# A decoder step on eight cores: cache copies issued by ScalarE, window scores in four column groups, splits and squares reordered

## The chip, the cores and the metric

The kernel runs on all 8 cores of one Trainium2 chip. The metric is device time in microseconds (us) of the slowest core, the lower the better. There is one launch and no exchange between the cores.

## The reference

One layer of a decoder is computed for 512 prompt tokens and for 8 sequences that each add 4 tokens to 2048 cached positions. Cut to what matters:

```python
a = rmsnorm(h, g_attn)
cq, ckv, kr, qs, ks, vs = split(a @ w_in)         # two groups of 8 heads
# group A: latent attention, keys and values decompressed from 256 latent columns
q = rmsnorm(cq) @ w_qb;  latent = rmsnorm(ckv);  k_nope, v = latent @ w_kvb
# group B: windows (128,1), (512,4), (2048,16), merged by their denominators
h = h + concat(rmsnorm(o_a), rmsnorm(o_b)) @ w_o
f = rmsnorm(h);  h = h + (silu(f @ w_gate) * (f @ w_up)) @ w_down
y = h + sigmoid(rmsnorm(h) @ w_ple_gate + b) * (p @ w_ple_proj)
```

Besides y the outputs hold the new latent, key and value rows, and the window buffers of each sequence: its cached keys and values without the first 4 rows, with the 4 new ones behind them. The shift of these buffers is a plain copy of 2044 rows of 512 floats for the keys and as many for the values, from one place in DRAM to another.

## The kernel before

**Work of a core.** Each core projects keys and latents of all 512 prompt tokens, owns 64 prompt tokens and one sample sequence (68 rows in all, `RQ`), and copies the caches of that sequence. The five engines run programs written out by hand that meet at semaphores.

**Products in three passes.** A weight piece is 128x2048 floats (1 MB; some are smaller). ScalarE rounds it to its high part (`hi`, `next_hi`, line 486), VectorE subtracts to get the low part (`next_lo`, line 1338), and TensorE multiplies high by high, low by high and high by low (`passes`, lines 803 to 805). Pieces lie in a ring of six slots, later ten. SyncE issues the load of a piece when the slot's last user is done (`piece`, line 393), all in one queue, in the order of `PIECES`. A cached page of latents is gathered by GpSimd (`gather_pages`, line 437) and then treated as a weight: `pt0` and `pt1` hold eight pages each.

**Banks.** Two PSUM banks are fixed (`LONG_A`, `LONG_B`), the other six go round in the order of the list `UNITS`: a unit may begin when the unit six places before it has been evacuated.

**The stages.** Projections of ks, latents, vs, cq and qs (to about 96 us), `w_qb` (to 105), attention of the prompt tokens interleaved with decompression (units `S`, `T`, `va`, `kn`), then the scores of the cached window keys (`sw0`, `sw1`, line 991), the absorbed queries (`qa`), rotary scores (`rp0` to `rp3`), scores of new keys (`nw`), 16 pages (`page(i)`, lines 1039 to 1041) with steps of other work in between (`PAGE_STEPS`), output projection (`wo`, `woB0`), gate and up, down, and the gated embedding (`pp`, `pg`).

**Window scores before the change.** `SW` has 32 rows (head and query). For each of four pairs of heads `c` a product with a stationary 128x32 tile is added up in one bank, 512 columns and 384 columns, so eight products, two instructions each. Seven transposes of 32x128 turn the result at page 1 (`wT`).

**The copies before the change.** `copy(z)` moves 511 rows (1022 KB) as 7 runs on each of 16 lines of work. `COPIES` puts three behind piece `qs0`, one behind `cv1` and four behind `pg3`, the last piece, all in SyncE's queue. At the end SyncE stores y in two halves through the same queue and waits for them; GpSimd waits for the eight copies (`out_c`).

**Squares.** The square sum of output group A (`out_squares("sA", 2)`) stands between the two halves of product `wo0`; ScalarE takes its root (`out_root`) after two splits.

Of the kernel before, what the change touches and what calls it, by code (L numbers as in the profile page):

```python
# [21 lines left out]
ACT = mybir.ActivationFunctionType  # L22
# [4 lines left out]
P = 128  # L27
# [55 lines left out]
COPIES = {"qs0": 3, "cv1": 1, "pg3": 4}  # L83
# [21 lines left out]
UNITS += ["kn0", "kn1", "T1", "ex0", "ex2", "S2", "kn2", "kn3", "qx", "T2", "S3", "qA0", "qA1", "sw0", "sw1", "T3"]  # L105
UNITS += ["qa", "rp0", "rp1", "rp2", "rp3", "nw"]
# [5 lines left out]
UNITS += ["pan", "pbn", "S6", "S7", "sB", "woB0", "mT0", "mB0", "oAl", "T6", "den0", "T7", "oAT", "wo0", "sA", "wo1", "fT0", "g0", "fT1", "u0"]  # L112
# [31 lines left out]
def build(nc, xT, xtok, wst, wkp, gF, gT, bias, cst, ptab, ptabk, pgt, pgl, pgk, pown, ck, cv, y, o_lk, o_ks, o_vs, o_ck, o_cv):  # L144
    with ExitStack() as ctx:
# [97 lines left out]
        SW = at("SW", [HQ, NW * P], o_sw)  # L243
# [139 lines left out]
        def summed(name):  # L383
            return SUMS.index(name) + 1
# [4 lines left out]
        def _(sp):  # L389
# [5 lines left out]
            def copy(z):  # L395
                dst, src = ((o_ck, ck), (o_cv, cv))[z // 4]
                n = (PAST - NQ) // 4
                to, of = (x[z % 4 * n + r:(z % 4 + 1) * n + r, :].rearrange("r c -> (r c)").rearrange("(j a n) -> a j n", j=7, a=16)
                          for x, r in ((dst, 0), (src, NQ)))
                sp.dma_start(to, of).then_inc(out_c, 16)  # L400

            copies = iter(range(8))
# [13 lines left out]
            for name in NAMES[2:]:  # L416
                if name not in GATHERED:
                    piece(name)
                for _ in range(COPIES.get(name, 0)):
                    copy(next(copies))  # L420
                if name == "vs1":
                    sp.dma_start(wkRaw[:, :, 0:512], wkp).then_inc(wk_in, 16)
# [49 lines left out]
        def _(act):  # L472
# [15 lines left out]
            weights = iter(WEIGHTS[1:])  # L488

            def next_hi():  # L490
                name = next(weights, None)
                if name:
                    hi(name)

# [50 lines left out]
            next_hi()  # L545
            for t in range(5):
                wait_full(act, f"vs{t}")
                act.activation(vs[:, t, :], B(f"vs{t}")[:, :], ACT.Copy, scale=rx[:, t:t + 1]).then_inc(free[bank(f"vs{t}")], 1)
# [74 lines left out]
            latent_values((2, 3))  # L623
            turned(0)
# [7 lines left out]
            turned(2)  # L632
            act.wait_ge(sums, summed("kn"))
            rms_root("kn", nkn[:, :], nkn[:, :], NOPE)
            exp(3)
# [5 lines left out]
            for i, n in enumerate((512, NW * P - 512)):  # L641
                wait_full(act, f"sw{i}")
                act.activation(SW[:, i * 512:i * 512 + n], B(f"sw{i}")[0:HQ, 0:n], ACT.Copy).then_inc(free[bank(f"sw{i}")], 1)
            turned(3)
# [3 lines left out]
            for j in range(4):  # L648
                wait_full(act, f"rp{j}")
                act.activation(ST[:, 0:NPG, :].rearrange("p (g j) n -> p j g n", j=4)[:, j], B(f"rp{j}")[:, 0:P].rearrange("p (g n) -> p g n", n=HQ),  # L650
                               ACT.Copy).then_inc(free[bank(f"rp{j}")], 1)

# [29 lines left out]
            for i in range(NPG):  # L682
# [4 lines left out]
                if i in (2, 4, 9):  # L687
                    next_hi()
                if i == 6:
                    exp(4)  # L690
# [30 lines left out]
            next_hi()  # L721
            next_hi()
            out_root("sA", 0)
# [52 lines left out]
        def _(pe):  # L776
# [209 lines left out]
            for c in range(HP):  # L986
                name = f"ck{c // 2}"
                wait_piece(pe, name)
                for i, n in enumerate((512, NW * P - 512)):
                    off = c % 2 * NW * P + i * 512  # L990
                    ins = mm(B(f"sw{i}")[0:HQ, 0:n], qX[:, HP + c, :], ring[:, slot(name), off:off + n], start=(c == 0), stop=(c == HP - 1))  # L991
                    if c == HP - 1 and i == 0:
                        end("sw0", ins)
                if c == HP - 1:
                    end("sw1", ins)
                elif c % 2:
                    ins.then_inc(used, 1)
            turned(3)
# [24 lines left out]
            values(3)  # L1023
# [85 lines left out]
            for i in range(NPG):  # L1109
# [3 lines left out]
                if i == 0:  # L1113
                    pe.wait_ge(kn_n, NT)
                    pe.wait_ge(kn_c, NT)
                    keys_turned(0)
                    keys_turned(1)
                if i == 1:
                    for z in range(2):
                        wait_evacuated(pe, f"sw{z}")  # L1120
                    b = begin("wT")
                    for t in range(NW):
                        ins = turn(b[:, t * HQ:(t + 1) * HQ], SW[:, t * P:(t + 1) * P])
                    end("wT", ins)
                    keys_turned(2)
# [80 lines left out]
            projected(LONG_B, (7,), 1, 4).then_inc(full[7], 1)  # L1206

# [3 lines left out]
            projected(B("wo0"), (0, 1), 0, 0)  # L1211
            out_squares("sA", 2)
            end("wo0", projected(B("wo0"), (2, 3), 0, 0))
# [109 lines left out]
        def _(v):  # L1323
# [184 lines left out]
            masked(3)  # L1508
            recip_of("kn", nkn[:, :])
            for t in range(NT):  # L1510
                v.tensor_tensor(kA[:, t, :, 0:NOPE], kA[:, t, :, 0:NOPE], spread(nkn[:, t * H:(t + 1) * H], NOPE), ALU.mult).then_inc(kn_n, 1)
            probs(3)
# [88 lines left out]
            for i in range(NPG):  # L1601
# [9 lines left out]
                if i in (2, 4, 10):  # L1611
                    next_lo()
# [238 lines left out]
```

## Time and profile before

| | us |
|---|---|
| three timed runs | 340.22, 338.49, 339.10 (median 339.1) |
| the profiled execution | 339.35 |
| its span, slowest core (core 2) | 337.6 |
| spans of the eight cores | 331.9 to 337.6 |
| TensorE busy, core 2 | 305.8 (91%) |
| VectorE, ScalarE, GpSimd busy | 219.5, 211.1, 42.9 |
| bytes moved by core 2 | 83.88 MB, mean 248 GB/s, best slice 346 GB/s |

The span runs from the first instruction to the last on one core. Times within the profile count from its start. Busy time of TensorE is modelled from pipelined matmuls, so busy does not mean at peak rate.

### The profile page before, as it was taken

How to read it: one execution, taken by the hardware profiler on the slowest of the kernel's cores; microseconds unless marked ns; L12 is line 12 of the kernel's file. 1: busy time of each engine (PE TensorE's matmuls, PEld its weight loads, DVE VectorE, ACT ScalarE, POOL GpSimd, SP SyncE). 2: the span in 40 equal slices, each digit the busy share in tenths (PEclk: the TensorE clock that was granted, in tenths of full speed). 3: DMA queues.
4: the chain of work that ended last, by engine and by line, in shares of the span. 5: the costliest groups of instructions: out<-in, count | busy, mean ns of one | idle time of the engine just before them, and what ended most of it. 6: DMA issues, size and time to landing. Idle time of an engine off the chain costs nothing.

```text
span 337.6 us, 4470 instructions; the slowest of 8 cores (331.9 to 337.6 us)
## 1 busy us (share of the span) xinstructions
PE 305.8 (91%) x1759; PEld 215.0 (64%) x1759; DVE 219.5 (65%) x252; ACT 211.1 (63%) x304; POOL 42.9 (13%) x54
## 2 busy tenths in 40 slices
PE   0899999999999999999899997999999999999730
PEld 0678899888886344698669464555666686655410
DVE  1660478940787536426667695979988979977640
ACT  3557788133885558559545759495966679665610
POOL 0000310000022444324434010000000000000000
PEclk9999999999999999989999999999999999999985
DMA  7999995996995126777989979999999999999991
GB/s 177 317 321 324 319 323 198 241 167 143 226 318 182 51 58 203 233 186 225 286 225 257 252 201 265 289 305 331 346 324 342 343 333 334 339 346 216 158 169 69
DMA packets 14805, 83.88 MB, mean 248 GB/s; under 512 B 2487, under 2 KB 2500, under 8 KB 7232
## 3 DMA queue, kind: packets, MB, share of 16 engines
q1 hardware_dynamic: 12528, 78.14, 78.8%
q0 software_dynamic: 1968, 5.16, 5.7%
q10 hardware_dynamic: 288, 0.28, 0.4%
q8 instruction: 14, 0.23, 0.3%
q14 instruction: 7, 0.06, 0.1%
HBM read 82.95 MB, written 9.01 MB: 272 GB/s over the span
## 4 chain that ended last, share of the span: by engine, by line
PE 68%; DMA 12%; DVE 8%; ACT 6%; issue 2%; SPq 1%; DVEq 0%; ACTq 0%
PE ps L803 15%; PE ps L805 15%; PE ps L804 15%; DMA ring<-in_wst 12%; PE ps L934 4%; PE ps L793 4%; DVE ringLo L1338 3%; PE ps L1039 2%; PE ps L1040 2%; PE ps L1041 2%; PE ps L991 2%; ACT moreHi L486 2%; PE ps L922 2%; ACT ringHi L486 1%; PE ps L902 1%
## 5 line engine op out<-in xcount | busy, mean ns | idle before, releaser
L1338 DVE TENSOR_TENSOR ringLo<-ring,ringHi 128x2048 fp32r<-128x2048 f32 (+2 forms) x27 | 58.2, 2160 | 25.1 <-ACT ringHi L486 25.1
L803 PE MATMUL ps<-ringHi,xHi 128*128 128x512 f32 (+2 forms) x144 | 52.6, 366 | 9.7 <-DVE ringLo L1367 9.2
L486 ACT ACTIVATE ringHi<-ring 128x2048 fp32r<-128x2048 f32 (+2 forms) x27 | 48.7, 1809 | 15.9 <-PE ps L805 10.7
L804 PE MATMUL ps<-ringHi,xLo 128*128 128x512 f32 (+2 forms) x144 | 52.0, 361 | 0.0
L805 PE MATMUL ps<-ringLo,xHi 128*128 128x512 f32 (+2 forms) x144 | 51.9, 361 | 0.0
L803 PEld LDWEIGHTS ps<-ringHi,xHi 128*128 128x128 f32 x144 | 27.4, 190 | 14.8 <-DVE ringLo L1367 9.2
L1338 DVE TENSOR_TENSOR ringLo<-ring,moreHi 128x2048 fp32r<-128x2048 f32 x12 | 27.4, 2287 | 5.2 <-ACT moreHi L486 5.2
L804 PEld LDWEIGHTS ps<-ringHi,xLo 128*128 128x128 f32 x144 | 27.5, 191 | 3.8
L805 PEld LDWEIGHTS ps<-ringLo,xHi 128*128 128x128 f32 x144 | 27.4, 190 | 3.9
L805 PE MATMUL ps<-ringLo,fHi 128*68 128x512 f32 (+1 forms) x68 | 25.9, 380 | 0.0
L486 ACT ACTIVATE moreHi<-ring 128x2048 fp32r<-128x2048 f32 x12 | 22.9, 1905 | 4.0 <-DMA ring<-in_wst 4.0
L1338 DVE TENSOR_TENSOR moreLo<-more,ringHi 128x2048 fp32r<-128x2048 f32 x10 | 22.6, 2286 | 4.1 <-ACT ringHi L486 4.1
L803 PE MATMUL ps<-ringHi,fHi 128*68 128x512 f32 (+1 forms) x64 | 24.4, 381 | 0.3 <-issue 0.3
L804 PE MATMUL ps<-ringHi,fLo 128*68 128x512 f32 (+1 forms) x64 | 24.2, 378 | 0.0
L1039 PE MATMUL ps<-wkHi,ringHi 128*128 128x272 f32 x64 | 20.5, 321 | 1.5 <-DVE m L1546 1.5
L803 PE MATMUL ps<-moreHi,fHi 128*68 128x512 f32 (+1 forms) x48 | 18.3, 381 | 3.2 <-DVE ringLo L1338 2.8
L1536 DVE TENSOR_REDUCE ssq<-sqPage 128x8 f32<-128x512 f32 (+1 forms) x17 | 11.5, 683 | 14.5 <-ACT sqPage L662 13.4
L437 POOL DMA_INDIRECT ring<-in_pgt,pidx x16 | 17.2, 1077 | 25.2 <-PE ps L934 9.4
L437 POOL DMA_INDIRECT ring<-in_pgl,pidx x16 | 16.7, 1044 | 27.5 <-PE ps L1041 25.6
L486 ACT ACTIVATE ringHi<-more 128x2048 fp32r<-128x2048 f32 x10 | 18.9, 1905 | 1.1 <-DMA more<-in_wst 1.1
L1040 PE MATMUL ps<-wkLo,ringHi 128*128 128x272 f32 x64 | 18.8, 294 | 0.0
L1041 PE MATMUL ps<-wkHi,ringLo 128*128 128x272 f32 x64 | 18.7, 293 | 0.0
(324 smaller groups left out, 614.0 us busy)
## 6 DMA issues: line engine op xcount, KB each, us to landing
ring<-in_wst SPq DMA_DIRECT2D x34, 1024.0 KB, 12.4
more<-in_wst SPq DMA_DIRECT2D x14, 1024.0 KB, 11.6
out_o_ck<-in_ck SPq DMA_DIRECT2D x4, 1022.0 KB, 11.5
out_o_cv<-in_cv SPq DMA_DIRECT2D x4, 1022.0 KB, 32.4
ring<-in_wst SPq DMA_DIRECT2D x5, 768.0 KB, 6.6
xt<-in_xtok SPq DMA_DIRECT2D x4, 512.0 KB, 20.5
xRaw<-in_xT SPq DMA_DIRECT2D x3, 640.0 KB, 13.0
ring<-in_wst SPq DMA_DIRECT2D x2, 896.0 KB
```

The costliest lines, as they stand in the source:

```text
L437: pool.indirect_dma_start(dst, None, src, bass.IndirectOffsetOnAxis(ap=rows, axis=0)).then_inc(name_sem, 16)
L486: act.activation(high(name, 0, n), raw(name, 0, n), ACT.Copy).then_inc(w_hi, 1)
L793: return pe.transpose(dst, src, C[0:n, C_ID:C_ID + n])
L803: mm(out, hi, wpart(name, 0, c0, n), start=first, stop=False)
L804: mm(out, lo, wpart(name, 0, c0, n), start=False, stop=False)
L805: return mm(out, hi, wpart(name, 1, c0, n), start=False, stop=last)
L934: ins = mm(b[:, :], latT[:, c, t * P:(t + 1) * P], wkv[:, z, c, :], start=(c == 0), stop=(c == KC - 1))
L1039: mm(dst, hi, wkHi[:, c, w], start=(c == 0), stop=False)
L1040: mm(dst, hi, wkLo[:, c, w], start=False, stop=False)
L1041: ins = mm(dst, lo, wkHi[:, c, w], start=False, stop=(c == KC - 1))
L1338: v.tensor_tensor(low(name, 0, n), raw(name, 0, n), high(name, 0, n).bitcast(F32), ALU.subtract).then_inc(w_lo, 1)
L1536: v.tensor_reduce(ssq[rows, i, :], heads(sqPage[rows, i % 3, :], NOPE), AX.X, ALU.add).then_inc(pg_sum, 1)
```

## The change

All eight copies leave SyncE's queue. ScalarE issues them on its own queue: three after the splits of `wkv` weights and of `cq1`, three after `latent_values((2, 3))`, one after page 0, one after page 5. The window scores of the four pairs of heads go to four groups of 32 rows of the bank, each a product of its own, and `SW` has 128 rows; the sum over the four groups is made where `SW` is turned, by a product with a 128x32 constant in place of the transpose. Unit `T3` moves behind `nw`, `values(3)` behind page 0; `exp(3)` and `probs(3)` move ahead of root and reciprocal of `kn`. The splits at pages 2, 4 and 9 (ScalarE) and 2, 4 and 10 (VectorE) move to pages 4, 7, 9 and 4, 7, 10. The squares of `sA` are summed before `wo0`, and their root is taken after one split.

```diff
-COPIES = {"qs0": 3, "cv1": 1, "pg3": 4}
-UNITS += [... "S3", "qA0", "qA1", "sw0", "sw1", "T3"]
-UNITS += ["qa", "rp0", "rp1", "rp2", "rp3", "nw"]
+UNITS += [... "S3", "qA0", "qA1", "sw0", "sw1"]
+UNITS += ["qa", "rp0", "rp1", "rp2", "rp3", "nw", "T3"]
-UNITS += [... "oAT", "wo0", "sA", "wo1", ...]
+UNITS += [... "oAT", "sA", "wo0", "wo1", ...]
-        SW = at("SW", [HQ, NW * P], o_sw)
+        SW = at("SW", [P, NW * P], o_sw)
 # SyncE
-                for _ in range(COPIES.get(name, 0)):
-                    copy(next(copies))
 # ScalarE
+            def copy_caches(n_of):
+                n = (PAST - NQ) // 4
+                for z in [next(copies) for _ in range(n_of)]:
+                    dst, src = ((o_ck, ck), (o_cv, cv))[z // 4]
+                    to, of = (x[z % 4 * n + r:(z % 4 + 1) * n + r, :].rearrange("r c -> (r c)").rearrange("(j a n) -> a j n", j=7, a=16)
+                              for x, r in ((dst, 0), (src, NQ)))
+                    act.dma_start(to, of).then_inc(out_c, 16)
             act.activation(wkHi[:, :, 0:512], wkRaw[:, :, 0:512], ACT.Copy).then_inc(wk_hi, 1)
             next_hi()
+            copy_caches(3)
             latent_values((2, 3))
+            copy_caches(3)
             turned(2)
+            exp(3)
             act.wait_ge(sums, summed("kn"))
             rms_root("kn", nkn[:, :], nkn[:, :], NOPE)
-            exp(3)
-                act.activation(SW[...], B(f"sw{i}")[0:HQ, 0:n], ACT.Copy)
-            turned(3)
+                act.activation(SW[...], B(f"sw{i}")[:, 0:n], ACT.Copy)
             ...
+            turned(3)                       # after the four rp units
-                if i in (2, 4, 9):
+                if i in (4, 7, 9):
                     next_hi()
+                if i in (0, 5):
+                    copy_caches(1)
-            next_hi()
             out_root("sA", 0)
+            next_hi()
 # TensorE
-            for c in range(HP):
-                ... mm(B(f"sw{i}")[0:HQ, 0:n], qX[:, HP + c, :], ring[...], start=(c == 0), stop=(c == HP - 1))
-            turned(3)
+            for i in range(2):
+                wait_piece(pe, f"ck{i}")
+            for i, n in enumerate((512, NW * P - 512)):
+                for c in range(HP):
+                    ... mm(B(f"sw{i}")[c * HQ:(c + 1) * HQ, 0:n], qX[:, HP + c, :], ring[...], start=True, stop=True)
             end("nw", ins)
-            values(3)
+            turned(3)
                 if i == 0:
+                    values(3)
-                        ins = turn(b[:, t * HQ:(t + 1) * HQ], SW[:, t * P:(t + 1) * P])
+                        ins = mm(b[:, t * HQ:(t + 1) * HQ], SW[:, t * P:(t + 1) * P], cols(C_DH, HQ), start=True, stop=True)
+            out_squares("sA", 2)
             pe.wait_ge(f_lo, 2)
             begin("wo0")
-            projected(B("wo0"), (0, 1), 0, 0)
-            out_squares("sA", 2)
-            end("wo0", projected(B("wo0"), (2, 3), 0, 0))
+            end("wo0", projected(B("wo0"), (0, 1, 2, 3), 0, 0))
 # VectorE
             masked(3)
+            probs(3)
             recip_of("kn", nkn[:, :])
             ...
-            probs(3)
-                if i in (2, 4, 10):
+                if i in (4, 7, 10):
                     next_lo()
```

## Rows read from the trace of the kernel before

**Rows 1.** Span and mean granted clock of core 0, from the cores' spans.

```profile
core 0: 336.7 us, clock 0.976
```

**Rows 2.** The page, part 2: GB/s in the 40 slices of the span.

```profile
GB/s 177 317 321 324 319 323 198 241 167 143 226 318 182 51 58 203 233 186 225 286 225 257 252 201 265 289 305 331 346 324 342 343 333 334 339 346 216 158 169 69
```

**Rows 3.** Windows of core 2: busy us by engine, PEclk, DMA share, GB/s.

```profile
142.00:144.00 2.00, 2.00 (x26) 1.77 (x26) 0.29 (x2) 0.79 (x4) 0.00 (x0) 0.50 0.83 155
306.00:324.00 18.00, 15.46 (x68) 8.45 (x66) 13.02 (x12) 10.76 (x11) 0.00 (x0) 1.00 1.00 165
```

**Rows 4.** Chain that ended last, core 2, near the end: start us, us, what.

```profile
292.66 22.45 DMA ring<-in_wst
```

**Rows 5.** TensorE timeline of core 2: start us, us, line, op, tiles, idle.

```profile
132.32 6.20 PE L991 MATMUL ps<-ring,qX 128*32 128x512 f32 x16
...
143.46 0.60 PE L1039 MATMUL ps<-wkHi,ringHi 128*128 128x272 f32 x1
...
148.39 0.61 PE L793 MATMUL ps<-C,SW 32*128 32x32 f32 x7
...
162.11 0.40 PE L1039 MATMUL ps<-wkHi,ringHi 128*128 128x272 f32 x1 [1.47 <-DVE m L1546]
...
172.95 1.92 PE L1074 MATMUL ps<-ring,ST 128*32 128x512 f32 x14
...
199.03 0.63 PE L1193 MATMUL ps<-C,OnA 128*128 128x32 f32 x4
...
319.42 0.45 PE L803 MATMUL ps<-moreHi,fHi 128*68 128x512 f32 x1 [1.84 <-DVE ringLo L1338]
```

**Rows 6.** Tile out_o_cv, core 2: four copies, their issue and time to landing.

```profile
L400 SPq DMA_DIRECT2D out_o_cv<-in_cv x4: 587/605/654, 293.0 to 295.0; - x4
DMA to landing us min/median/max: 24.4/32.4/38.3
```

**Rows 7.** SyncE's last waits on cores 2, 0, 4: us, times, longest.

```profile
SPq L145 <- DMA out_y<-out: 5.6, 1, 5.6
SPq L145 <- PEq L145: 4.5, 1, 4.5
...
SPq L145 <- DMA out_y<-out: 5.3, 1, 5.3
SPq L145 <- PEq L145: 2.8, 1, 2.8
...
SPq L145 <- DMA out_y<-out: 8.6, 1, 8.6
SPq L145 <- PEq L145: 1.8, 1, 1.8
```

**Rows 8.** VectorE timeline of core 0, its last instruction.

```profile
327.47 0.69 DVE L1727 TENSOR_TENSOR out<-hid,h 68x512 f32<-68x512 f32 x1
```

**Rows 9.** Tile xRaw of core 2, loads at the start: time to landing.

```profile
DMA to landing us min/median/max: 3.8/11.5/13.8
```

**Rows 10.** VectorE timeline of core 2, the split of the first pages.

```profile
137.26 2.29 DVE L1338 TENSOR_TENSOR ringLo<-ring,ringHi 128x2048 fp32r<-128x2048 f32 x1 [0.98 <-ACT ringHi L486]
```

**Rows 11.** ScalarE timeline of core 2, six of its instructions.

```profile
69.05 1.92 ACT L486 ACTIVATE ringHi<-ring 128x2048 fp32r<-128x2048 f32 x1 [9.05 <-PE ps L805]
...
92.58 2.86 ACT L486 ACTIVATE ringHi<-ring 128x1536 fp32r<-128x1536 f32 x2
96.63 0.70 ACT L564 ACTIVATE sq<-ps,rx 128x512 f32<-128x512 f32 x1 [1.20 <-PE ps L805]
...
206.98 1.28 ACT L676 ACT_TABLE_LOAD   x1
...
210.53 0.43 ACT L680 ACTIVATE fHi<-fT 128x272 fp32r<-128x272 f32 x1 [0.20 <-DVE fT L1568]
```

**Rows 12.** SyncE's queue, core 2: issue of the first two pieces of w_qb.

```profile
82.59 0.33 SPq L393 DMA_DIRECT2D ring<-in_wst  x1
...
85.31 0.33 SPq L393 DMA_DIRECT2D ring<-in_wst  x1
```

More of the change, by code:

```diff
@@ L104 @@
 UNITS += ["cqT", "lT0", "lT1", "lTn", "kTn", "kT0", "kT1", "qb0", "qb1", "kT2", "kT3", "qsT", "ex1", "va0", "va1", "S0", "va2", "va3", "S1", "T0"]
-UNITS += ["kn0", "kn1", "T1", "ex0", "ex2", "S2", "kn2", "kn3", "qx", "T2", "S3", "qA0", "qA1", "sw0", "sw1", "T3"]
-UNITS += ["qa", "rp0", "rp1", "rp2", "rp3", "nw"]
+UNITS += ["kn0", "kn1", "T1", "ex0", "ex2", "S2", "kn2", "kn3", "qx", "T2", "S3", "qA0", "qA1", "sw0", "sw1"]
+UNITS += ["qa", "rp0", "rp1", "rp2", "rp3", "nw", "T3"]
 PAGE_STEPS = {0: ["KT0", "KT1"], 1: ["wT", "KT2"], 2: ["KT3", "KT4"], 3: ["KT5", "KT6"], 4: ["KT7", "mT1"], 5: ["S4"],
@@ L111 @@
     UNITS += [f"pa{i}", f"pb{i}"] + PAGE_STEPS.get(i, [])
-UNITS += ["pan", "pbn", "S6", "S7", "sB", "woB0", "mT0", "mB0", "oAl", "T6", "den0", "T7", "oAT", "wo0", "sA", "wo1", "fT0", "g0", "fT1", "u0"]
+UNITS += ["pan", "pbn", "S6", "S7", "sB", "woB0", "mT0", "mB0", "oAl", "T6", "den0", "T7", "oAT", "sA", "wo0", "wo1", "fT0", "g0", "fT1", "u0"]
 for n in range(1, len(FF)):
@@ L393, in piece @@
                 sp.dma_start(raw(name, 0, n), wst[STORED.index(name), :, 0:n]).then_inc(apart_in[name] if name in APART else ring_in[slot(name)], 16)
[L395 to L402, printed above, removed]
             sp.dma_start(xRaw[:, 0, :], xT[:, 0, :]).then_inc(x_in[0], 16)
@@ L486, in hi @@
                 act.activation(high(name, 0, n), raw(name, 0, n), ACT.Copy).then_inc(w_hi, 1)
-            weights = iter(WEIGHTS[1:])
+            weights, copies = iter(WEIGHTS[1:]), iter(range(8))
             def next_hi():
@@ L642, in _ @@
                 wait_full(act, f"sw{i}")
-                act.activation(SW[:, i * 512:i * 512 + n], B(f"sw{i}")[0:HQ, 0:n], ACT.Copy).then_inc(free[bank(f"sw{i}")], 1)
-            turned(3)
+                act.activation(SW[:, i * 512:i * 512 + n], B(f"sw{i}")[:, 0:n], ACT.Copy).then_inc(free[bank(f"sw{i}")], 1)
             wait_full(act, "qa")
@@ L721, in _ @@
             next_hi()
+            out_root("sA", 0)
             next_hi()
-            out_root("sA", 0)
             next_hi()
@@ L985, in _ @@
                 begin(f"sw{i}")
-            for c in range(HP):
-                name = f"ck{c // 2}"
-                wait_piece(pe, name)
-                for i, n in enumerate((512, NW * P - 512)):
+            for i in range(2):
+                wait_piece(pe, f"ck{i}")
+            for i, n in enumerate((512, NW * P - 512)):
+                for c in range(HP):
                     off = c % 2 * NW * P + i * 512
[L991 to L997, printed above, removed]
-            turned(3)
+                    ins = mm(B(f"sw{i}")[c * HQ:(c + 1) * HQ, 0:n], qX[:, HP + c, :], ring[:, slot(f"ck{c // 2}"), off:off + n], start=True, stop=True)
+                    if i == 1 and c == 1:
+                        ins.then_inc(used, 1)
+                end(f"sw{i}", ins)
             wait_piece(pe, "wkt")
```

## The prediction

> **What bounds the kernel now.** I read the end first, since the change takes work away from it. After VectorE's last instruction on core 0, which ends at 328.16 (327.47 plus 0.69 [rows 8]), 8.5 us go by until the span of 336.7 is over [rows 1]. SyncE's waits say where: 5.3 us for the store of y, 2.8 us for the other engines [rows 7], and 0.4 us are left for the issue. Core 2, the slowest, spends 5.6 and 4.5 us, core 4 spends 8.6 and 1.8 [rows 7]. What the store meets is seen in the row of the copies: four were issued from 293.0 to 295.0, and the slowest took 38.3 us [rows 6], so the last one issued may have landed as late as 333.3, when the arithmetic had long ended. Then I read the chain of waits backwards. On core 2 it leaves TensorE at 315.13 for the landing of the last piece, `pg3`, 22.45 us after its issue at 292.66 [rows 4], and TensorE stands still for 1.84 us before it uses the piece at 319.42 [rows 5]. The windows say that the transfer engines are busy all the time from 306 to 324 but move only 165 GB/s [rows 3], against 346 in the best slice [rows 2]: a copy reads and writes DRAM. A copy of 1.05 MB thus costs 1.05 / 165, about 6.3 us of all sixteen engines, a piece of 1 MB about 3.1.
>
> Everywhere else TensorE sets the pace, with short gaps (1.47 us before page 7, behind VectorE [rows 5]). So an edit is worth what it takes from TensorE's line, minus what ScalarE or VectorE can't follow.
>
> **The end, part by part.** Without copies in flight, how long does the store of y (136 KB) take? No store stands alone in the trace. The nearest row is a load of 320 KB at the very start, landing in 3.8 us [rows 9]; about 1 us of it is transfer at the best slice's rate, so 2.8 are fixed, and 136 KB add 0.4: I take 3.2. Bounds: 2.8, and the 5.3 of core 0 if the copies never mattered. The wait for the others I take as 1.8, as on core 4, where y itself came last [rows 7]; bound 2.8. Core 0 then ends at 328.16 + 0.4 + 3.2 + 1.8 = 333.6. Core 2, by the same sum, had its last instruction at 337.6 - 5.6 - 4.5 - 0.4 = 327.1, and it also gains the 1.8 us at `pg3` (without copies behind it the piece comes in time; next in line is VectorE's split, which I let cost the remaining 0.04): 325.3 + 5.4 = 330.7. So core 0 becomes the slowest, and the end is worth 337.6 - 333.6 = **4.0 us** (0.9 with the upper bounds, 4.4 with the lower).
>
> **Window scores.** Eight products in sixteen instructions took 6.20 us [rows 5]. The trace has products in four groups of rows elsewhere: seven of 512 columns, two rounds, in 1.92 us (line 1074) [rows 5], so 0.96 a round. Here there is one round of 512 and one of 384 columns: 0.96 + 0.72 = 1.7, which frees 4.5 us (bounds: 4.5, and nothing if the groups don't overlap). How much of this reaches page 0, which began at 143.46 [rows 5]? VectorE's split of the first pages ran at 137.26 [rows 10], after the scaling of the `kn` keys; now masked(3), exp(3) and probs(3) come before that root, with ScalarE's table change (1.28 us, like the row at 206.98 [rows 11]) still in it, and I put the split at 137.75 to 140.0. The wait that takes over: `T3` now takes the bank of `qa`, and `qa` is given back by VectorE right after that split, at 140.3. Four transposes (0.6) later, at 140.9, page 0 can begin: 2.5 us earlier instead of 4.5. Against it: values(3), 0.7 us, now stands behind page 0; seven products of 128x32 replace seven transposes (0.61 us, line 793 [rows 5]) and cost by the row of two such products in 0.63 (line 1193) [rows 5] 7 x 0.3 = 2.1 at most and, with overlap, 1.7: +1.1; and the clock. It was granted at 0.50 in the window 142 to 144, level 1.2 GHz, after small products [rows 3]; TensorE will now stand idle for some 2.5 us before page 0, so I let all of page 0 run at that level: +0.4. Left: 2.5 - 0.7 - 1.1 - 0.4 = **0.3 us** (bounds -1.0 and +2.5).
>
> **Splits and squares.** The gap of 1.47 us [rows 5] is behind VectorE's split at page 4, and a split stays there, now of `pt1`: nothing gained. The third of them moves to page 7, where ScalarE is less loaded but exp(4) brings its table load (1.28) too: up to -0.4. The copies at pages 0 and 5 cost ScalarE 0.6 us each [rows 6], covered by its gaps. For `sA` the root comes one split (1.9 us) earlier, but ScalarE has no gap there and must do the same splits before it can round `fT` at 210.53 [rows 11], on which gate and up wait; TensorE's wait only moves from before `fT0` to after it: +0.1. Together 0 (-0.5 to +0.3).
>
> **The copies on their new places.** The first three were issued behind `qs0`, when no piece was due. Now they follow the split that ends at 70.97 (69.05 plus 1.92 [rows 11]) and need 3 x 6.3 = 19 us of the engines, until about 91 if alone. SyncE issues the three pieces of `w_qb` (768 KB, 2.3 us each) from 82.59 on, the second at 85.31 [rows 12], and ScalarE splits the first two at 92.58, one behind the other [rows 11]. Behind them wait the evacuation of `qs` at 96.63, with 1.20 us to spare [rows 11], and behind that the rounding of `cq`, for which TensorE waits: whatever comes later than 94.06 + 1.2 stalls TensorE one for one. If the two queues share the time evenly, the first piece is moved by 88.6 and the second by 93.2, landing at about 95.0: 0.9 late, inside the margin. Bounds: 0, and 3.1 us if they take turns (below). Nearest to it stands the load of 320 KB that landed in 3.8 us with another queue's load started right behind it [rows 9], so I take the even share, and **-0.5 us** for a margin of 0.3. The later copies meet only pieces with ten or more us to spare, and the gathers (second rival).
>
> **Sum.** 4.0 + 0.3 + 0 - 0.5 = 3.8. The profiled execution took 339.35 for a span of 337.6; 3.8 less is 335.55. The median of the runs shown lies 0.25 below the profiled one: forecast **335.3 us**. What a measurement of this kernel can tell from no change is 0.5%, 1.7 us.
>
> **Rivals.**
> 1. *Turns between the queues, at `w_qb`.* If an engine alternates between the queues one run at a time, a copy's run (a seventh of 6.3 us, 0.9) stands against a row of the piece (2.3 / 8, 0.29). At 84 some nine of 21 runs are left; eight turns of 1.19 us bring the first piece in at 93.5, the second at 96.6, landed at 98.4 against 94.06 needed: 4.3 late, less 1.2, 3.1 us lost. Put in place of the 0.5 taken above: 335.3 - 0.5 + 3.1 = 337.9, no change that can be told. For it: the transfer engines are saturated there. Against it: nothing but the one row at the start. The Trainium skill, "DMA: Bandwidth & Descriptors", Queues, rings and completion order, says that each engine goes round between the queues packet by packet; by that rule this rival holds, and no row of the kernel before decides it.
> 2. *Slower: the same turns at the gathers of `pt0`.* The second batch of copies follows the evacuation at 116.06 [rows 11] and lasts 21 x 0.9 = 19 us, to 138. The last three gathers (24 short runs an engine) then end with it, landing at about 140.3, where ScalarE wants them at 135.6: 4.7 us lost on top. 337.9 + 4.7 = 342.6. The sign turns once the two losses together exceed 3.8 + 0.5 + 1.7 = 6.0 us. Against it: the gathers' rows are 1 KB, and several may go in a turn; then they land by 131.
> 3. *The groups carry.* If VectorE keeps pace or the clock stays up, 2 us more arrive: 333.3.
> 4. *The end does not shorten.* The store takes 5.3 us and the wait 2.8 on core 0 even alone: its span stays at 336.7 and the end is worth 0.9; with 0.3 and -0.5 that makes 339.1 - 0.7 = 338.4.
>
> **How the numbers follow.** Forecast (own range 334.1 to 336.7) 0.50; rival 1 0.22, rival 2 0.09, rival 3 0.14, rival 4 0.05. Faster than 337.4: 0.50 + 0.14 + a quarter of rival 1 = 0.70. Slower than 340.8: 0.09. The same: 0.21. The range takes in rivals 1, 3 and 4 in their middle and leaves out rival 2 and the tails: 333.0 to 338.6.
>
> **What would show it.** SyncE's wait for y near 3 us and for the others near 2 on every core; no gap before `pg3`; line 991 at 1.7 us; page 0 at about 141 with a gap before it ended by VectorE; ScalarE's split of the second `w_qb` piece without a wait for its load. A wait for a load there, or before the split of `pt0`, would be the start of rivals 1 and 2 and make the prediction wrong.

## The result, and the profile after

The change made the kernel slower: 342.54 us against 339.50 for the kernel before on the same chip, a ratio of 1.0095 with the 95% interval 1.0061 to 1.0129. The forecast was 335.3 and the range ended at 338.6. In some executions the cores of one die or of both show a lower clock and the time is some per cent longer: the medians here and below take in all timed runs, the ratios and their intervals leave such runs out. One execution was profiled at 342.41 us; its slowest core, core 4, has a span of 340.6.

The end did what was forecast, and more. SyncE's last waits on core 4, us, times, longest (compare [rows 7]):

```profile
SPq L144 <- DMA out_y<-out: 3.2, 1, 3.2
SPq L144 <- PEq L144: 0.2, 1, 0.2
```

The store takes the 3.2 us forecast; the second wait is nearly gone, 0.2 instead of the 1.8 allowed for. On this core the two waits shrank from 10.4 to 3.4 us, and the gap before `pg3`, 1.84 us on core 2 before and 0.33 on core 4, is 0.18 on core 4 now. So time must have been lost earlier. TensorE's own waits on core 4, by what ended them, say where:

```profile
PE ps L794 <- ACT qsS L563: 6.9, 1, 6.9
PE ps L1010 <- ACT SW L642: 1.9, 1, 1.9
PE ps L906 <- DVE ST L1550: 1.7, 1, 1.7
```

None of these three is in the kernel before. The largest stands behind the evacuation of `qs`, at `w_qb`. ScalarE's timeline of core 4 there (start, us, operation, and in brackets the idle time before it; compare [rows 11]):

```profile
69.76 3.17 ACTq L490 DMA_DIRECT2D out_o_ck<-in_ck  x3
...
99.69 1.48 ACT L475 ACTIVATE ringHi<-ring 128x1536 fp32r<-128x1536 f32 x1 [6.34 <-DMA ring<-in_wst]
103.17 1.48 ACT L475 ACTIVATE ringHi<-ring 128x1536 fp32r<-128x1536 f32 x1 [2.00 <-DMA ring<-in_wst]
105.13 0.68 ACT L563 ACTIVATE qsS<-ps,rx 128x512 f32<-128x512 f32 x1
```

ScalarE waits 6.34 and 2.00 us for two pieces that it had in time before. SyncE's queue holds one row close to the copies' issue, a piece of 1 MB:

```profile
69.67 0.33 SPq L392 DMA_DIRECT2D ring<-in_wst  x1
```

The windows of core 4 (busy us by engine, PEclk, DMA share, GB/s) show what the transfer engines did meanwhile:

```profile
68.00:72.00 4.00, 4.00 (x20) 3.30 (x19) 1.08 (x5) 1.92 (x1) 0.00 (x0) 1.00 0.00 0
72.00:76.00 4.00, 4.00 (x19) 3.34 (x18) 3.11 (x2) 1.38 (x2) 0.00 (x0) 1.00 0.99 265
76.00:80.00 4.00, 4.00 (x19) 3.30 (x19) 0.00 (x0) 0.69 (x1) 0.00 (x0) 1.00 1.03 168
...
88.00:92.00 4.00, 4.00 (x30) 3.79 (x30) 2.40 (x3) 3.28 (x5) 0.00 (x0) 1.00 0.91 156
92.00:96.00 4.00, 4.00 (x19) 2.97 (x18) 2.89 (x3) 1.28 (x5) 0.00 (x0) 1.00 0.92 223
...
100.00:104.00 4.00, 0.00 (x0) 0.00 (x0) 2.25 (x2) 2.00 (x2) 0.00 (x0) 0.63 0.95 329
104.00:108.00 4.00, 2.13 (x10) 2.05 (x11) 2.15 (x3) 4.00 (x9) 0.00 (x0) 0.50 1.06 369
```

Read it downwards: nothing moves until 72, then the piece issued at 69.67, whose last packets mix with the copies' first ones (75.4), then 156 to 168 GB/s, which is the rate of copies, and from 92 on a higher rate again.

The same profile tells the two queues apart: q10 is ScalarE's, with the copies, q1 is SyncE's, with the pieces. A packet here is what the profile counts as one; 9344 bytes, a run, for a copy. Core 4 from 86 to 90, then from 92 to 96 (packets, MB, share of the 16 engines' time):

```profile
q10 hardware_dynamic: 82, 0.64, 96.5%
```

```profile
q10 hardware_dynamic: 56, 0.52, 50.7%
q1 hardware_dynamic: 60, 0.37, 41.0%
```

The first piece of `w_qb` was issued at 83.27, and its queue moves nothing until 90.7: 7.4 us, where the piece issued at 69.67 to idle engines needed 2.4 until its first packet (72.0). On the eight cores the delay is 6.1 to 7.4 us. From then on the two queues get about as many packets each; the copies' last one moves at 99.3. So the piece has to pass a backlog first, and then it takes turns with what is left of the copies.

TensorE's clock is granted at 0.63 and then 0.50 (the 1.2 GHz level) after its stall, which makes the first products behind it slow as well. From `cq`'s first product in `w_qb` to the start of the values of the cached keys core 4 took 10.3 us against 8.5 before.

The stage of the window scores and the pages, TensorE on core 4 (compare [rows 5]; the row at 151.14 is the start of page 0):

```profile
142.41 1.71 PE L992 MATMUL ps<-ring,qX 128*32 128x512 f32 x16
...
147.97 1.18 PE L1010 MATMUL ps<-qX,krT 32*128 32x32 f32 x32 [1.95 <-ACT SW L642]
...
150.40 1.08 PE L794 MATMUL ps<-C,pr 128*128 128x128 f32 x4 [0.54 <-DVE wkLo L1512]
...
151.14 0.57 PE L1036 MATMUL ps<-wkHi,ringHi 128*128 128x272 f32 x1
...
157.84 1.65 PE L1121 MATMUL ps<-C,SW 128*128 128x32 f32 x14
...
172.26 0.39 PE L1036 MATMUL ps<-wkHi,ringHi 128*128 128x272 f32 x1 [1.25 <-DVE m L1543]
...
179.75 1.08 PE L906 MATMUL ps<-KTA,qTA 96*64 96x512 f32 x4 [1.72 <-DVE ST L1550]
```

The groups work (6.20 us became 1.71), but two gaps follow (1.95 and 0.54), and a new one of 1.72 stands where the split at page 7 keeps VectorE.

The stages of core 4, in us, each from the start of one product to the start of the next named (the last from TensorE's end to the end of the span):

| stage | before | after |
|---|---|---|
| start to values of the cached keys | 109.41 | 117.76 |
| from there to the window scores | 24.64 | 24.65 |
| window scores to page 0 | 10.54 | 8.73 |
| page 0 to the first product with `dg` | 19.52 | 22.83 |
| from there to the first gate product | 47.66 | 49.12 |
| gate, up, down and projections | 110.44 | 110.46 |
| TensorE's end to the span's end | 14.1 | 7.1 |

Their differences add up: 8.35 + 0.01 - 1.81 + 3.31 + 1.46 + 0.02 - 7.0 = 4.3, the 340.6 less 336.3 of this core. Core 4 was one of the better ones before. The mean over all eight cores of rows three and four together is 30.97 us before and 31.35 after.

### The profile page after: what moved, and what is told of

Its sections match the earlier page's. It is cut to its first block, busy times and chain, and to the rows that moved or that the text cites. A ratio compares the mean times of both kernels' runs of the same rounds, so it can differ in the third digit from the quotient of the medians.

```text
span 340.6 us, 4484 instructions; the slowest of 8 cores (333.9 to 340.6 us)
## 1 busy us (share of the span) xinstructions
PE 307.0 (90%) x1766; PEld 219.0 (64%) x1766; DVE 219.0 (64%) x252; ACT 210.5 (62%) x304; POOL 43.6 (13%) x54
## 4 chain that ended last, share of the span: by engine, by line
PE 69%; DVE 12%; DMA 7%; ACT 7%; issue 4%; ACTq 0%; DVEq 0%
PE ps L804 17%; PE ps L806 17%; PE ps L805 17%; DMA ring<-in_wst 7%; PE ps L935 4%; PE ps L794 3%; DVE ringLo L1335 3%; PE ps L1036 2%; PE ps L1038 2%; PE ps L1037 2%; ACT ringHi L475 2%; ACT moreHi L475 1%; PE ps L903 1%; PE ps L906 1%; PE ps L923 1%
## 5 line engine op out<-in xcount | busy, mean ns | idle before, releaser
L426 POOL DMA_INDIRECT ring<-in_pgl,pidx x16 | 17.8, 1110 | 33.9 <-PE ps L1038 33.6
L1036 PE MATMUL ps<-wkHi,ringHi 128*128 128x272 f32 x64 | 20.6, 323 | 1.3 <-DVE m L1543 1.3
L426 POOL DMA_INDIRECT ring<-in_pgt,pidx x16 | 15.9, 991 | 30.4 <-PE ps L806 14.0
L475 ACT ACTIVATE ringHi<-more 128x2048 fp32r<-128x2048 f32 x10 | 18.9, 1906 | 1.4 <-DMA more<-in_wst 1.4
## 6 DMA issues: line engine op xcount, KB each, us to landing
xt<-in_xtok SPq DMA_DIRECT2D x4, 512.0 KB, 18.9
```

Source lines behind the costliest of these rows:

```text
L426: pool.indirect_dma_start(dst, None, src, bass.IndirectOffsetOnAxis(ap=rows, axis=0)).then_inc(name_sem, 16)
L475: act.activation(high(name, 0, n), raw(name, 0, n), ACT.Copy).then_inc(w_hi, 1)
L1036: mm(dst, hi, wkHi[:, c, w], start=(c == 0), stop=False)
```

## The experiments

The runs fall in three groups: the first four (kernel before at 336.24 us) and the second four (336.74) were on one chip, the last four (339.17) on another. The two kernels of the change were measured in runs of their own (339.50). So ratios are compared closely within a group only; across groups I compare the lengths of stages. All line numbers are those of each kernel's own profile.

### No copies at all

```diff
-            copy_caches(3)        # behind the split of cq1, and behind latent_values
-                if i in (0, 5):
-                    copy_caches(1)
```

> The kernel after the change with all eight cache copies left out (the two cache outputs are not written), and with GpSimd's wait for them. Theory A: the loss is the first batch of three copies, which keeps the pieces of w_qb from landing; TensorE's wait of 6.9 us before the transposes of qs goes, with the slow clock behind it some 9.4 us in all, and the time falls from 342.4 to 333 (332 to 334). Rival B: the reordering of T3, of the splits and of the window scores costs the time; it stays above 338.

Measured: 332.87 us, ratio 0.9894 (0.9868 to 0.9920). The wait for `qsS` is gone, the waits for `SW` (1.9) and for `ST` (1.7) stay. With all copies the kernel is about 1% slower than before, without any about 1% faster: the copies are the loss, as theory A has it. The run leaves out the first batch and the others alike; which of them costs is for the next run to say.

### The first batch ten microseconds earlier

```diff
+            copy_caches(3)
             next_hi()
-            copy_caches(3)
```

> The kernel after, with the first batch of three copies issued by ScalarE ahead of the split of cq1 in place of behind it, at about 60.7 instead of 69.8, when the transfer engines were idle. Theory A (it is the time of the batch): the three copies end by about 81, the w_qb pieces land as in the kernel before, 333 to 334. Rival C (it is ScalarE's queue, which takes turns with SyncE's): a wait for the w_qb pieces stays, 337 or more.

Measured: 333.97 us, ratio 0.9936 (0.9917 to 0.9955), with all eight copies made and on the same queue. The same three copies, issued at 56 to 60 on the eight cores in place of 69 to 70, cost TensorE no wait at `w_qb`. The two queues of core 3, the slowest, from 80 to 84:

```profile
q10 hardware_dynamic: 91, 0.70, 42.1%
q1 hardware_dynamic: 90, 0.61, 36.4%
```

Here too the queues take turns, packet for packet: the piece of 1 MB, issued at 71.61, moved its first packet at 77.4 and shared the engines with the copies from there on. But the last packet of the copies moved at 84.0, and the first piece of `w_qb` was issued at 85.21. That ScalarE's queue holds the copies does no harm by itself.

### The first batch in SyncE's queue, at the same time

```diff
                 if name not in GATHERED:
                     piece(name)
+                if name == "qs1":
+                    for z in range(3):
+                        copy(z)
```

> The kernel after, with the first batch of three copies issued by SyncE in its own queue right behind piece qs1, so at the same time as in the kernel after (about 70) but in one queue with the pieces; the other five stay with ScalarE. Theory A: the time decides, the w_qb pieces stand behind 19 us of copies whichever queue holds them: 341 to 344. Rival C: one queue takes no turns, the wait is gone: 333 to 335.

Measured: 341.63 us in the profiled execution, its slowest span 339.8 (the median of five runs is 352.91; no ratio is given). One wait of TensorE and one row of ScalarE on core 7:

```profile
PE ps L803 <- ACT qsS L572: 6.1, 1, 6.1
```

```profile
99.06 1.48 ACT L485 ACTIVATE ringHi<-ring 128x1536 fp32r<-128x1536 f32 x1 [5.60 <-DMA ring<-in_wst]
```

In one queue the piece comes as late as across two (ScalarE's split of it starts at 99.1, against 99.7). The values of the cached keys start at 114.6 in the mean of the eight cores, against 114.9 in the changed kernel. So theory A holds: the time of the batch decides, not the queue. That the two come out alike does not mean that there are no turns: in the changed kernel, where the turns began at 90.7, only some 0.8 MB of the copies' 3.1 was left to take them with.

### The kernel before without its four last copies

```diff
-COPIES = {"qs0": 3, "cv1": 1, "pg3": 4}
+COPIES = {"qs0": 3, "cv1": 1}
```

(Half of one cache is not copied.)

> The kernel before with the last four copies (the value cache) left out, so that half of the cache output is not written; GpSimd waits for four. All theories: the end is worth what the prediction gave it, 4.0 us: 335.5 (335 to 336). If it is nearer 339, the end was not bound by the copies.

Measured: 331.60 us, ratio 0.9859 (0.9826 to 0.9892): the end is worth 4.6 us, 0.6 more than forecast. The expectation of 335.5 was set against a kernel before at 339.5; on this chip it stood at 336.24. The waits are 2.9 for the store and 0.2 for the others.

### The kernel before with the end's copies spread

```diff
-COPIES = {"qs0": 3, "cv1": 1, "pg3": 4}
+COPIES = {"qs0": 3, "wkt": 3, "cv1": 1, "wo1": 1}
```

> The kernel before with all eight copies kept in SyncE's queue and nothing else changed, but none at the end: three behind qs0 as before, three behind wkt (issued near 101.5, when the transfer engines have little to do until 128), one behind cv1 as before, one behind wo1 (near 157). If the end alone is the gain and copies cost only where pieces are due, the time is that of the kernel before without its end copies, 4.6 us below the kernel before, plus at most 1: ratio 0.986 to 0.990. Rival: copies cost wherever they stand; ratio 0.995 or more.

Measured: 332.16 us, ratio 0.9865 (0.9836 to 0.9893), all copies made. It beats both kernels: one line, all in SyncE's queue, each batch behind a piece after which the next ones aren't urgent. SyncE's last waits on core 6, the slowest:

```profile
SPq L145 <- DMA out_y<-out: 2.9, 1, 2.9
SPq L145 <- PEq L145: 0.2, 1, 0.2
```

### The early batch with the splits back at their old pages

The second experiment's kernel, and then

```diff
-                if i in (4, 7, 9):
+                if i in (2, 4, 9):
-                if i in (4, 7, 10):
+                if i in (2, 4, 10):
```

> The kernel after with the first batch ahead of the split of cq1 and, beside that, the splits back at pages 2, 4, 9 (ScalarE) and 2, 4, 10 (VectorE). Theory: the split at page 7 makes VectorE late with the scores' subtraction and TensorE waits 1.7 us before S5; with the old places that wait goes and the time falls 1.7 us below the run with the early batch, ratio about 0.988. Rival: the load only moves to pages 2 and 3, no gain, 0.993.

Measured: 338.42 us over twelve scattered runs, ratio 0.9956 (0.9916 to 0.9995), where 0.988 was expected. The wait for `ST` is gone on every core. But core 2 of the profiled execution, at 336.2 us by far its slowest, shows what the old places can cost; a row of ScalarE and a wait of TensorE:

```profile
162.19 1.91 ACT L475 ACTIVATE ringHi<-wo2Raw 128x2048 fp32r<-128x2048 f32 x1 [3.36 <-DMA wo2Raw<-in_wst]
```

```profile
PE ps L1036 <- DVE m L1543: 4.9, 1, 4.9
```

ScalarE waits for `wo2`, which the old place splits two pages behind the copy that is issued at page 0. The other seven cores wait 1.5 to 1.9 us for `m`, where it was 1.5 before the change, and have spans of 327.0 to 330.5. In four of the other executions one or two cores stand at 335.3 to 337.0 in the same way, in three none does, which is why the times scatter. So the later splits of the changed kernel have a use that I had costed at nothing: they cover for that copy. Why it strikes one core and not another is open.

### Copies in shorter runs

```diff
-"(j a n) -> a j n", j=7, a=16)
+"(j a n) -> a j n", j=56, a=16)
```

> The kernel after with each copy cut into eight times as many runs of an eighth of the length (1168 bytes in place of 9344), same bytes, same places. If an engine takes turns between the two queues run by run, the w_qb pieces now get most of the time and TensorE's wait of 6.9 us before the transposes of qs falls under 2 us, 334 to 336 on the chip of the record, ratio about 1.00 or below. If whoever was issued first goes first, or the DRAM is the limit, the wait stays at 6 to 7 us or grows with the number of runs: ratio 1.01 or more.

Measured: 370.26 us (364.47 to 397.04, no ratio is given), the slowest span of the profiled execution 365.6. Core 7, two rows of ScalarE, a window, and the two queues from 108 to 112:

```profile
69.93 9.27 ACTq L490 DMA_DIRECT2D out_o_ck<-in_ck  x3
...
103.95 1.48 ACT L475 ACTIVATE ringHi<-ring 128x1536 fp32r<-128x1536 f32 x1 [10.43 <-DMA ring<-in_wst]
```

```profile
84.00:88.00 4.00, 4.00 (x19) 3.31 (x18) 2.03 (x1) 3.71 (x3) 0.00 (x0) 1.00 1.14 81
```

```profile
q1 hardware_dynamic: 153, 1.09, 82.6%
q10 hardware_dynamic: 152, 0.17, 18.4%
```

From 84 to 88 runs of 1168 bytes are moved at 81 GB/s where runs of 9344 make 157, and issuing three copies takes 9.3 us instead of 3.2. The piece of `w_qb` issued at 83.44 moves its first packet at 95.85, 12.4 us later (10.5 to 12.4 on the eight cores), and its split starts 4.3 us later than in the changed kernel (103.95 against 99.69). From 98 on the queues get the same number of packets, and since a copy's packet is now small, the pieces get most of the bytes and of the time, as the expectation says of turns. But the wait before that has grown by more than the turns give back. The copies' last packet moves at 125.3, some 21 us after ScalarE had the piece: it did not have to wait until all that had been issued before it was through. What sets the wait before the first turn is open; it grew as the runs became shorter and more numerous.

### One copy in the first batch, five in the second

```diff
-            copy_caches(3)        # behind the split of cq1
+            copy_caches(1)
-            copy_caches(3)        # behind latent_values
+            copy_caches(5)
```

> The kernel after with one copy in the first batch and five in the second (behind latent_values of tiles 2 and 3). First batch: 6.3 us of transfers from 71 on end before w_qb is due, so the wait of 6.9 us goes. Second batch: 32 us of transfers from 118 on. If gathers wait behind copies as the w_qb pieces do, pt0 lands after 135 and TensorE waits before page 0 by 5 us or more (the prediction's second rival), ratio near 1.01; if they pass, the time is that of the early batch, ratio 0.993.

Measured: 347.18 us, ratio 1.0312 (1.0268 to 1.0357). No wait at `w_qb` is left, but on core 3 TensorE and ScalarE show these:

```profile
PE ps L1036 <- DVE m L1543: 10.1, 1, 10.1
```

```profile
ACT ringHi L475 <- DMA ring<-in_pgt,pidx: 8.7, 1, 8.7
```

The three queues of core 3 from 156 to 160, with the gathers in q0:

```profile
q10 hardware_dynamic: 45, 0.42, 46.7%
q1 hardware_dynamic: 47, 0.24, 30.5%
q0 software_dynamic: 53, 0.15, 19.3%
```

That is the forecast's second rival, turns at the gathers, real with five copies and at the gathers of `pt1` (page 0 itself starts at 142.0 and waits for nothing of the kind); with three copies it doesn't bite. The three queues get about the same number of packets, and a gather's packet is the smallest. The ratio is three times as far from 1 as was expected. What the engines still have to move when a load is needed decides, not the place in itself.

### The kernel before without any copies

```diff
-COPIES = {"qs0": 3, "cv1": 1, "pg3": 4}
+COPIES = {}
```

> The kernel before without any of its eight cache copies (the two copied caches are left out). It is the base that the kernel after without copies (ratio 0.989) lacks. Theory A, the moves of splits and squares lose more than the groups win: this kernel is faster than the kernel after without copies, ratio 0.983 to 0.986, since the kernel before without only the four last copies stands at 0.986. Rival B, the first four copies hide nothing and the reorder is neutral or a gain: ratio 0.989 or more.

Measured: 332.01 us, ratio 0.9796 (0.9758 to 0.9835). It is the base of the next two runs. From the values of the cached keys to TensorE's end its eight cores take 213.90 us in the mean, and the changed kernel without copies 215.42: the reordering loses 1.5 us in itself. In time the two lie 0.9 apart (332.01 and 332.87, on different chips). Theory A has the sign right; the ratio is below its range, as that of the next run is, for the kernel before stands at 339.17 on this chip and at 336.24 on the one that the ranges were taken from.

### The changed kernel without copies, splits at their old pages

The edit of the two lines above, on the kernel of the first experiment.

> The kernel after without any copies (both copied caches left out), with the splits of ScalarE and VectorE back at their pages of before (2, 4, 9 and 2, 4, 10). Theory A, the split at page 7 makes VectorE late for TensorE's last quarter of the pages: the wait of 1.7 us for ST is gone and the time falls by 1.5 us or more against the kernel after without copies, ratio 0.983 to 0.985. Rival B, the work of VectorE is the same in sum and the wait only goes to another page (as the 1.5 us before page 7 in the kernel before): ratio 0.988 to 0.990.

Measured: 331.94 us, ratio 0.9800 (0.9762 to 0.9838), the time of the run before this one. The wait for `ST` is gone, the stages last 213.71 us in the mean against 215.42 with the split at page 7. TensorE's waits on core 0, first here, then of the first experiment:

```profile
PE ps L1005 <- ACT SW L639: 2.0, 1, 2.0
...
PE ps L1031 <- DVE m L1538: 1.5, 1, 1.5
```

```profile
PE ps L901 <- DVE ST L1545: 1.7, 1, 1.7
PE ps L1031 <- DVE m L1538: 1.3, 1, 1.3
```

The split's move costs 1.7 us in the mean; on core 0 it is a wait of 1.7 for `ST`, with 0.2 given back at `m`. All else of the change but the copies, the groups taken in, comes out even with the kernel before (213.71 against 213.90).

### The groups alone

```diff
-                    ins = mm(B(f"sw{i}")[0:HQ, 0:n], qX[:, HP + c, :], ring[:, slot(name), off:off + n], start=(c == 0), stop=(c == HP - 1))
+                    ins = mm(B(f"sw{i}")[c * HQ:(c + 1) * HQ, 0:n], qX[:, HP + c, :], ring[:, slot(f"ck{c // 2}"), off:off + n], start=True, stop=True)
-                        ins = turn(b[:, t * HQ:(t + 1) * HQ], SW[:, t * P:(t + 1) * P])
+                        ins = mm(b[:, t * HQ:(t + 1) * HQ], SW[:, t * P:(t + 1) * P], cols(C_DH, HQ), start=True, stop=True)
```

> The kernel before without any copies (both copied caches left out), with only the window scores in four column groups and the products for wT that they need, nothing reordered. Theory A: 4.5 us of TensorE's line are freed but page 0 waits for VectorE's split of the first pages and the bank of qa, so some 1.5 to 2.5 us reach page 0 and wT takes 1.0 of them back: ratio 0.002 to 0.005 below that of the kernel before without copies. Rival B, what sets page 0 is VectorE alone and wT eats the rest: no difference, within 0.002.

Measured: 334.09 us, ratio 0.9862 (0.9817 to 0.9908). That is 2.1 us slower than without the groups, where a gain or nothing was expected; both theories missed. TensorE on core 4, the products and what follows them:

```profile
135.71 1.71 PE L990 MATMUL ps<-ring,qX 128*32 128x512 f32 x16
139.70 0.66 PE L792 MATMUL ps<-C,pr 128*128 128x128 f32 x4 [2.28 <-DVE pr L1478]
```

and the windows of the same core, after those of core 6 of the run without groups:

```profile
142.00:144.00 2.00, 2.00 (x59) 1.84 (x58) 0.52 (x3) 0.97 (x5) 0.77 (x1) 0.95 0.46 131
144.00:146.00 2.00, 2.00 (x14) 1.88 (x11) 0.00 (x0) 0.07 (x2) 0.00 (x0) 0.50 0.04 8
146.00:148.00 2.00, 2.00 (x15) 1.98 (x14) 0.20 (x1) 1.04 (x4) 0.00 (x0) 0.70 0.60 201
```

```profile
142.00:144.00 2.00, 2.00 (x35) 1.94 (x34) 0.97 (x2) 0.22 (x1) 0.00 (x0) 0.50 0.44 174
144.00:146.00 2.00, 2.00 (x34) 1.61 (x30) 0.29 (x2) 0.79 (x4) 0.00 (x0) 0.50 0.03 8
146.00:148.00 2.00, 2.00 (x11) 1.99 (x10) 0.00 (x0) 0.22 (x1) 0.00 (x0) 0.50 0.00 0
```

Of the 4.5 us freed on core 4, 2.3 turn into a wait for VectorE, and `wT` takes 1.0. The clock, which stood at the 1.2 GHz level for some 3.4 us (2 of the second window and the shares of the others), now stands there for all 6 us of the three windows, which costs an estimated 1.3, half of the 2.6 us more, as the clock is half. That is all of it: from the window scores to the product with `dg` this core takes 31.7 us, core 6 without groups 31.5. In the mean of the cores it is 32.2 against 31.2, so 1.0 of the 2.1 us is lost here. Most of the rest stands ahead of it: the values of the cached keys start 0.7 us later in the mean, and on core 4 at 111.1, ahead of anything that this edit touches. What makes that is not known.

### Only the copies moved

The kernel before, with all eight copies in ScalarE's queue at the changed kernel's places:

```diff
-COPIES = {"qs0": 3, "cv1": 1, "pg3": 4}
+            copy_caches(3)        # behind the split of cq1
+            copy_caches(3)        # behind latent_values
+                if i in (0, 5):
+                    copy_caches(1)
```

> The kernel before with only the copies moved: all eight on ScalarE's queue at the places of the kernel after (3, 3, 1, 1), none at the end; scores, splits and squares as before. Theory A, the loss is in the first batch and adds up: 8.4 us lost at w_qb less 4.6 us won at the end, ratio 1.009 to 1.013, and the wait of TensorE for the evacuation of qs is 6 to 7 us. Theory B, as A, but the copy at page 0 also holds wo2, which is split at page 2 here: a second wait of up to 5 us for VectorE or ScalarE behind it, ratio 1.015 to 1.027. Theory C, the loss needs the reordered steps: ratio 0.99 or less.

Measured: 343.99 us, ratio 1.0161 (1.0115 to 1.0207). That lies in the range of theory B, and its interval reaches into that of theory A. TensorE's waits on core 5, the slowest:

```profile
PE ps L794 <- ACT qsS L563: 5.9, 1, 5.9
PE ps L1040 <- DVE m L1547: 3.5, 1, 3.5
```

The second wait is 1.5 us before the change. ScalarE waits 1.34 us for `wo2` on this core, and on core 3 it waits 3.4 us for the gathers of `pt1`: the second loss of theory B. Moving the copies alone loses more at `w_qb` and at the pages than the 4.6 us that the end gives. Whether the part alone is slower than the whole change (1.0095, to 1.0129) the times don't tell, as the intervals meet.

## Why the prediction was wrong

**The step that failed** is "The copies on their new places". It charged -0.5 us for an even share of the two queues, with rival 1 at 3.1 us for turns. Measured are 8.35 us on core 4 (117.76 less 109.41), and 3.7 to 10.1 over the eight cores. Three things in it were off.

*The start.* The prediction lets the pieces of `w_qb` be served from their issue on. On core 4 the first of them moved nothing for 7.4 us, while the copies kept 95% of the engines' time. What came then was what the forecast and rival 1 assume: packet for packet, and from 92 to 96 nearly the same share of the time (51% and 41%). At that pace, 0.37 MB in 4 us, the piece of 0.79 MB takes an estimated 8.5 us: begun at 90.7 it is through at 99.2, and ScalarE had it at 99.69. Begun 2.4 us after its issue, as on idle engines, it would have been there 5 us earlier, an estimate too. The even share rested on one load at the start, which had no backlog in front of it, and that was the wrong row to take it from. In the second experiment the copies were through at 84.0 on the slowest core, ahead of `w_qb`'s issue at 85.21, and there was no wait.

*What was in front.* SyncE issues a piece of 1 MB at 69.67, right where the copies go. The prediction counted pieces only from 82.59, so 3.1 us of work were missing. The engines moved that piece first, from 72.0 on, and the copies' first packet came at 75.4, 5.6 us after their issue. All in all the engines had the piece (3.1 us), three copies (18.9) and the first of `w_qb` (2.3) to move from 72.0 on, by the prediction's own prices until 96.3. This sum comes near the arrival, 3.4 us short of it, since little was left to take turns with. It is no rule: with shorter runs, at 81 GB/s, three copies alone would take an estimated 39 us, and the piece was there at 103.95 with copies still going.

*What the stall costs besides.* After 6.9 us without a product TensorE's next ones ran at the 0.50 clock. From the transposes of `cq` (97.16, before 98.17) to the values of the cached keys core 4 takes 20.6 us against 11.2: 6.9 of stall and some 2.5 of slow clock, where the prediction took a stall one for one. The difference at the end is 8.35 and not 9.4 because this core came to the transposes 1.0 us earlier.

Rival 1 named the place, the sign and the turns. It had them begin at 84, didn't count the piece in front nor the clock, and so reached little more than a third of the loss. The Trainium skill, "DMA: Bandwidth & Descriptors", Queues, rings and completion order, says that an engine goes round between the queues packet by packet. The trace agrees once both queues are being served, if the packets that the profile counts are taken for these: 56 and 60 of them in 4 us in the changed kernel, 153 and 152 with short runs, 45, 47 and 53 where three queues had work. Ahead of that stood the wait for the first turn, 6.1 to 7.4 us.

**Splits and squares** were forecast at 0, with up to -0.4 for the split at page 7. That split alone costs 1.7 us (the changed kernel without copies, against the same with the old places). ScalarE's load was weighed, VectorE's wasn't: VectorE, not ScalarE, is what TensorE waits for at that page. The gap before page 7 stayed as forecast, at 1.25. `sA` cost nothing that can be seen.

**Window scores** came out as forecast in their parts: 1.71 us for the products (1.7), 1.65 for `wT` (1.7), page 0 2.4 us closer to the window scores than on core 2 before (8.73 against 11.14, forecast 2.5). The stretch up to the product with `dg` then gave back 2.5 us on the same comparison, where values(3), `wT` and the clock were put at 2.2. So the step gives -0.1 instead of +0.3, and -0.4 in the mean of eight cores. The clock is the mis-sized term: four of eight cores before were granted 1.00 throughout and took 30.1 us for the stage, the others 31.5 to 33.0; after, all eight fall to 0.50. The gap came from `SW`'s evacuation in part, which I hadn't listed.

**The end** was 4.0 and is 4.6 us (the kernel before without its last copies): the store at 3.2 was right, the wait for the other engines 0.2 where 1.8 was carried over from a core whose own four copies were still in flight. GpSimd waits for these at the end, and so in that row it was in part a wait for the copies.

Sum by measured parts: 4.6 gained at the end, about 1.7 lost at page 7, about 0.4 at the window scores: that is +2.5, and the 3.0 us slower that were measured ask for 5.5 lost at `w_qb`, which lies inside the 3.7 to 10.1 of the cores. How the cores combine into one slowest isn't worked out further. The first batch's moment alone gives nearly the same: 1.0095 with it at 70 and 0.9936 with it at 56 to 60, each against the kernel before on its own chip, is 1.6%, or 5.4 us. What is left between 0.9936 and 0.9894 without any copies, 1.4 us, is the price of making all eight copies with the first batch early.

## What to carry to other kernels

Before a bulk copy is put beside loads, list every byte issued ahead of the first load that someone waits for, including pieces issued in between, and place the copy so that it ends before that load is issued. A load issued behind a backlog had its first packet 6 to 7 us after its issue here and then got one packet in two; which queue held the copies made no difference. A product made faster is worth only what the next producer can follow, and if the gap that opens lets TensorE's clock fall, it can be worth less than nothing. When the end of a kernel is drawn out by copies, spreading them over slack stretches in the queue where they already are is one line, and was the best here of the kernels that make all copies.

## What the runs showed of the hardware

- A copy from DRAM to DRAM in runs of 9344 bytes kept a core's transfer engines busy at 156 to 168 GB/s, and in runs of 1168 bytes at 81 (84 to 88 on core 7), with all eight cores copying.
- Two or three queues with work get the same number of packets, whatever their size, but a queue that gets work while another has a backlog gets none at first: 6.1 to 7.4 us from issue to first packet behind copies in runs of 9344 bytes, 10.5 to 12.4 with runs of 1168, 0.9 to 2.5 for the piece that was issued to idle engines at 68.5 to 70.2.
- The cores differ in pairs. In the changed kernel the values of the cached keys start at 116.6 to 117.8 on cores 0, 2, 4 and 6 and at 112.1 to 113.3 on 1, 3, 5 and 7; with only the copies moved it is the odd ones that are late (116.9 to 118.3 against 111.0 to 113.1). In all twelve pairs of the profiled executions of the changed kernel, of the one with the batch in SyncE's queue and of the one with only the copies moved, the late core is the one that issued its copies later, by 0.7 to 3.4 us. Core 5 needed 2.0 us to issue its three copies and core 4 3.2. Why the second of a pair is served so much later was not tried.
- TensorE's clock at the pages is a matter of small margins: without copies and without groups, cores 0 and 2 kept the full clock through page 0 (30.1 us from the window scores to the product with `dg`) and the other six lost about 1.5 us to the 0.50 level, in the same execution.
